# The head of a hybrid retention / delta-rule block: conditioning vectors from TensorE products, and the first two weight tiles multiplied block by block together

**Trace summary.** How to read it: one execution, slowest core, us unless ns; L and a number is a source line. 1 busy time by engine, 2 the same in 40 slices (tenths; PEclk the granted TensorE clock), 3 DMA queues, 4 the chain that set the end, 5 groups by cost and what they waited for, 6 DMA issues and landing times. The chain is left out here.

```text
span 1047.2 us, 17239 instructions; the slowest of 8 cores (1039.4 to 1047.2 us)
## 1 busy us (share of the span) xinstructions
PE 939.0 (90%) x6012; PEld 830.8 (79%) x6012; DVE 702.7 (67%) x1645; ACT 526.3 (50%) x1315; POOL 262.3 (25%) x207
## 2 busy tenths in 40 slices
PE   3285898899999999999999999998898889999997
PEld 3154687688888887888787888887888789999996
DVE  3765868678678677678576566557766576666664
ACT  2243553862644663545664545565353465555452
POOL 0542341220110020100020100113244344444441
PEclk9998898999999999999999999999999989999998
DMA  8699746546534445543334433212222435555551
GB/s 258 201 268 313 247 172 220 175 155 225 160 123 161 156 146 215 158 137 107 120 101 141 124 119 121 81 61 64 82 97 82 142 107 177 180 181 163 181 182 61
DMA packets 60678, 161.38 MB, mean 154 GB/s; under 512 B 5424, under 2 KB 6704, under 8 KB 59952
## 3 DMA queue, kind: packets, MB, share of 16 engines
q1 hardware_dynamic: 55264, 142.97, 42.5%
q10 hardware_dynamic: 5328, 17.30, 5.0%
HBM read 142.43 MB, written 17.83 MB: 153 GB/s over the span
## 5 line engine op out<-in xcount | busy, mean ns | idle before, releaser
L545 PE MATMUL acc<-hT,w 128*128 128x512 f32 (+2 forms) x960 | 359.0, 374 | 25.1 <-POOL hT L1824 13.6
L547 PE MATMUL acc<-hT,w 128*128 128x512 f32 (+2 forms) x960 | 333.5, 347 | 0.0
L546 PE MATMUL acc<-hT,w 128*128 128x512 f32 (+2 forms) x960 | 333.2, 347 | 0.0
L1815 POOL TENSOR_TENSOR w<-raw,w 128x512 fp32r<-128x512 f32 x120 | 161.9, 1352 | 296.2 <-ACT w L877 296.2
L545 PEld LDWEIGHTS acc<-hT,w 128*128 128x128 f32 x960 | 187.0, 195 | 44.8 <-issue 19.5
L547 PEld LDWEIGHTS acc<-hT,w 128*128 128x128 f32 x960 | 186.2, 194 | 23.1
L546 PEld LDWEIGHTS acc<-hT,w 128*128 128x128 f32 x960 | 187.4, 195 | 14.0 <-issue 0.7
L877 ACT ACTIVATE w<-raw 128x512 fp32r<-128x512 f32 x208 | 128.6, 626 | 61.9 <-PE acc L547 32.2
L559 PEld LDWEIGHTS pm<-compact,mixA 128*128 128x128 f32 x512 | 68.4, 198 | 14.5 <-DVE compact L1404 6.9
L1630 DVE TENSOR_TENSOR w<-raw,w 128x512 fp32r<-128x512 f32 x88 | 68.9, 783 | 11.8 <-ACT w L877 11.8
L545 PE MATMUL acc<-hid,w 128*128 128x256 f32 x256 | 73.8, 288 | 2.9 <-DVE xb L1665 2.1
(11 more groups left out here) (258 smaller groups left out, 1654.6 us busy)
## 6 DMA issues: line engine op xcount, KB each, us to landing
raw<-in_w_all SPq DMA_DIRECT2D x104, 512.0 KB, 3.9
w<-w_split SPq DMA_DIRECT2D x96, 512.0 KB, 4.1
w_split<-w SPq DMA_DIRECT2D x32, 512.0 KB, 6.6
late<-in_ada_late ACTq DMA_DIRECT2D x30, 512.0 KB, 4.7
xb<-in_xT SPq DMA_DIRECT2D x4, 2048.0 KB, 12.1
mixA<-in_ada_first SPq DMA_DIRECT2D x12, 512.0 KB, 7.5
mixB<-in_ada_first SPq DMA_DIRECT2D x4, 512.0 KB, 11.2
late<-in_ada_late SPq DMA_DIRECT2D x2, 512.0 KB, 10.3
```

Source lines behind the costliest of these rows:

```text
L545: e.matmul(bank, whi, x[:, 0, :], start=first, stop=False)
L546: e.matmul(bank, whi, x[:, 1, :], start=False, stop=False)
L547: m = e.matmul(bank, wlo, x[:, 0, :], start=False, stop=last)
L1815: e.tensor_tensor(w2[:, 1, local % HALVES, :], raw[:, tile % NRAW, local % 2 * NT:(local % 2 + 1) * NT], w2[:, 0, local % HALVES, :].bitca ...
```

**Timings so far.**

| | before |
|---|---|
| time, median of 3 runs | 1047.3 us |
| time of the profiled execution | 1049.02 us |
| its span, slowest core (all cores 1039.4 to 1047.2) | 1047.2 us |
| TensorE busy | 939.0 us (90%) |
| VectorE / ScalarE / GpSimd busy | 702.7 / 526.3 / 262.3 us |
| granted TensorE clock, mean of the core | 0.975 |
| DMA moved | 161.38 MB, mean 154 GB/s |

**Reference program.**

```python
mod = silu(c) @ ada_w + ada_b                      # c: (1, 1024), ada_w: 1024 x 6144
shift_a, scale_a, gate_a, shift_m, scale_m, gate_m = split(mod, 6)
h = rmsnorm(x, norm_mix_w) * (1 + scale_a) + shift_a      # x: (1, 2048, 1024)
proj = h @ w_in                                    # 1024 x 4104
mixed = token_mix(proj, ...)                       # 4 retention heads, 4 gated delta-rule heads
x = x + gate_a * (mixed @ w_out)
h = rmsnorm(x, norm_mlp_w) * (1 + scale_m) + shift_m
x = x + gate_m * (square(relu(h @ w_ff1)) @ w_ff2)
return rmsnorm(x, norm_final_w)
```

**Patch.** Each conditioning block is now laid out by rows of `ada_w`, and TensorE multiplies its eight 128x128 parts with two equal columns of silu(c) (`scol`), accumulating in a bank; VectorE makes `A1` and `Bm` from that bank in two small steps. The squares of x are added on VectorE and summed by four products instead of 64. x arrives in two halves, the row copy of c (`crow`) later, and the steps of weight tiles 0 and 1 are taken in pairs between the conditioning blocks (`first_products`). The gate weights' splitting moves into the walk, four instead of three x blocks are normed by VectorE, and GpSimd's order is rearranged.

```diff
-HEAD = 3
+HEAD = 4
+TOGETHER = 2
...
-            e.dma_start(crow, c_row).then_inc(S["crow_in"], 16)
-            e.dma_start(xb[:, :, :], xT[0]).then_inc(S["x_in"], 16)
+            e.dma_start(xb[:, 0:4, :], xT[0][:, 0:4, :]).then_inc(S["x_head"], 16)
+            e.dma_start(xb[:, 4:8, :], xT[0][:, 4:8, :]).then_inc(S["x_in"], 16)
...
             load(0)
-            e.dma_start(wg[:, :, :], w_gate).then_inc(S["wg_in"], 16)
             for i in range(2 * KT):
                 if i >= ADA_RING:
                     e.wait_ge(S["ada_used"], i - ADA_RING + 1)
                 e.dma_start(ada_slot(i), ada_first[i]).then_inc(ADASEM[i % ADA_RING], 16)
-            for g in range(1, NRAW):
+                if i == 3:
+                    load(1)
+            for g in range(2, NRAW):
                 load(g)
+            e.dma_start(wg[:, :, :], w_gate).then_inc(S["wg_in"], 16)
+            e.dma_start(crow, c_row).then_inc(S["wg_in"], 16)
             e.dma_start(consts[:, 2:6, :], masks[:, 2:6, :]).then_inc(S["par_in"], 16)
...
-            def dense(d):
+            def dense(d, halves=1):
...
-                if k % 4 == 3:
-                    m.then_inc(S["w_used"], 1)
+                if k % (4 * halves) == 4 * halves - 1:
+                    m.then_inc(S["w_used"], halves)
...
             def column_sums(b):
-                e.wait_ge(S["sq_added"], (KT - 1) * b)
+                e.wait_ge(S["sq_added"], (KT - 1) * (b + 1))
...
-            def first_sums():
-                bC_free("ms_ready", 1)
-                for j in range(KT):
-                    e.wait_ge(S["sq_ready"], j + 1)
-                    for t in range(SUB):
-                        m = e.matmul(pm[:, t, 0:2], sub(first_square(j), t), ones[:, 0:2], start=j == 0, stop=j == KT - 1)
-                m.then_inc(S["colsum_ready"], 1)
+            def conditioning(j):
+
+                if j >= 2:
+                    e.wait_ge(S["mod_ready"], 2 * (j - 1))
+                for i in (2 * j, 2 * j + 1):
+                    e.wait_ge(ADASEM[i % ADA_RING], 16 * (i // ADA_RING + 1))
+                    for k in range(KT):
+                        m = e.matmul((bD, bE)[j % 2][:, i % 2 * 2:i % 2 * 2 + 2], sub(ada_slot(i), k), scol[:, 2 * k:2 * k + 2],
+                                     start=k == 0, stop=k == KT - 1)
+                    m.then_inc(S["ada_used"], 1)
+
+            def first_products(k):
+
+                if k < KT:
+                    dense(k, halves=2)
+                if k > 0:
+                    dense(KT + k - 1, halves=2)
...
-            first_sums()
+            column_sums(0)
+            e.wait_ge(S["silu_c"], 5)
+            conditioning(0)
             row_everywhere(0)
+            conditioning(1)
+            conditioning(2)
+            first_products(0)
+            conditioning(3)
+            first_products(1)
+            first_products(2)
+            for j in range(4, KT):
+                conditioning(j)
+                first_products(j - 1)
+            first_products(KT - 1)
+            first_products(KT)
...
                     for d in steps(w, s):
-                        dense(d)
+                        if d >= TOGETHER * KT:
+                            dense(d)
...
-                        if s == 9:
+                        if s == (9 if b else 12):
                             gate_columns(b)
...
                 cols = slice(DELTA_HEADS[i][0] * P, (DELTA_HEADS[i][-1] + 1) * P)
                 e.activation(osq[:, :, cols], og[:, :, cols], ACT.Square).then_inc(S["own_sq"], 1)
 
-            e.wait_ge(S["crow_in"], 16)
-            e.activation(flat(yc[:, :, :]), crow, ACT.Tanh, scale=0.5).then_inc(S["silu_c"], 1)
             e.wait_ge(S["mod_par_in"], 32)
+            e.activation(scol, ccol, ACT.Tanh, scale=0.5).then_inc(S["silu_c"], 1)
...
             e.wait_ge(S["row_ready"], 1)
             e.activation(row0, bC, ACT.Copy).then_inc(S["row_copied"], 1)
-            e.wait_ge(S["wg_in"], 16)
-            e.activation(wgs[:, 0, :, 0:8], wg[:, :, :], ACT.Copy).then_inc(S["wg_split"], 1)
-            e.activation(wgs[:, 1, :, 0:8], wg[:, :, :], ACT.Copy).then_inc(S["wg_split"], 1)
-            e.activation(wgs[:, 1, :, 8:16], wg[:, :, :], ACT.Copy, scale=0.0).then_inc(S["wg_split"], 1)
             for j in range(KT):
                 modulated(0, j)
                 h_high(0, j)
-            for local in range(2, LEAD):
-                hi(local)
+                if j == 1:
+                    for local in range(2, LEAD):
+                        hi(local)
+            e.wait_ge(S["wg_in"], 32)
+            e.activation(flat(yc[:, :, :]), crow, ACT.Tanh, scale=0.5).then_inc(S["silu_c"], 1)
...
                         h_high(b, j)
                 for s in range(SLOTS):
                     if w == 0 and s == 6:
+                        e.activation(wgs[:, 0, :, 0:8], wg[:, :, :], ACT.Copy).then_inc(S["wg_split"], 1)
+                        e.activation(wgs[:, 1, :, 0:8], wg[:, :, :], ACT.Copy).then_inc(S["wg_split"], 1)
+                        e.activation(wgs[:, 1, :, 8:16], wg[:, :, :], ACT.Copy, scale=0.0).then_inc(S["wg_split"], 1)
...
             def add_square(b, j):
                 e.wait_ge(S["sq_ready"], KT * b + j + 1)
                 if j > 1:
-                    e.wait_ge(S["sq_added"], (KT - 1) * (b - 1) + j - 1)
-                e.tensor_tensor(sqrow, sqrow, sqp[:, j % 2, :], ALU.add).then_inc(S["sq_added"], 1)
+                    e.wait_ge(S["sq_added"], (KT - 1) * b + j - 1)
+                e.tensor_tensor(sqrow, first_square(0) if b == 0 and j == 1 else sqrow,
+                                sqp[:, j % 2, :] if b else first_square(j), ALU.add).then_inc(S["sq_added"], 1)
...
+                if i == 0:
+                    e.wait_ge(S["silu_c"], 6)
+                    e.scalar_tensor_tensor(out=crow, in0=flat(yc[:, :, :]), scalar=one, in1=crow, op0=ALU.add,
+                                           op1=ALU.mult).then_inc(S["silu_c"], 1)
+                    e.wait_ge(S["silu_c"], 7)
...
-            def ada_sum(i):
-
-                j, shift = divmod(i, 2)
-                at = j if shift else KT + j
-                piece = ada_slot(i)
-                e.wait_ge(ADASEM[i % ADA_RING], 16 * (i // ADA_RING + 1))
-                e.tensor_tensor_reduce(out=piece, in0=piece, in1=crow, scale=0.5, scalar=adab[:, at:at + 1], op0=ALU.mult,
-                                       op1=ALU.add, accum_out=mod[:, at:at + 1]).then_inc(S["ada_used"], 1)
-                e.wait_ge(S["ada_used"], i + 1)
-                if shift:
-                    e.tensor_scalar(Bm[:, :, j], realm, mod[:, j:j + 1], None, ALU.mult).then_inc(S["mod_ready"], 1)
-                else:
-                    e.scalar_tensor_tensor(out=A1[:, j:j + 1], in0=mod[:, at:at + 1], scalar=one, in1=nrm[:, j:j + 1],
-                                           op0=ALU.add, op1=ALU.mult).then_inc(S["mod_ready"], 1)
+            def first_mods(j):
+
+                e.wait_ge(S["ada_used"], 2 * j + 2)
+                bank = (bD, bE)[j % 2]
+                e.scalar_tensor_tensor(out=A1[:, j:j + 1], in0=bank[:, 0:1], scalar=scale_bias[:, j:j + 1],
+                                       in1=nrm[:, j:j + 1], op0=ALU.add, op1=ALU.mult).then_inc(S["mod_ready"], 1)
+                e.scalar_tensor_tensor(out=Bm[:, :, j], in0=bank[:, 2:3].to_broadcast([P, SEQ // OWN]), scalar=adab[:, j:j + 1],
+                                       in1=realm, op0=ALU.add, op1=ALU.mult).then_inc(S["mod_ready"], 1)
 
...
-            e.scalar_tensor_tensor(out=crow, in0=flat(yc[:, :, :]), scalar=one, in1=crow, op0=ALU.add,
-                                   op1=ALU.mult).then_inc(S["silu_c"], 1)
+            e.scalar_tensor_tensor(out=scol, in0=scol, scalar=one, in1=ccol, op0=ALU.add, op1=ALU.mult).then_inc(S["silu_c"], 1)
             e.wait_ge(S["silu_c"], 4)
-            e.wait_ge(S["mod_par_in"], 32)
-            for i in range(2 * KT):
-                ada_sum(i)
-                if i == 3:
-                    mean_squares(0)
-                if i == 5:
-                    diagonal(0)
-                if i == 8:
-                    e.wait_ge(S["row_copied"], 1)
-                    for j in range(HEAD):
-                        e.tensor_tensor(xb[:, j, :], xb[:, j, :], bC, ALU.mult).then_inc(S["xn_head"], 1)
-                if i in (11, 13, 15):
-                    h_low(0, i - 10)
-                if i == 6:
-                    e.wait_ge(S["wg_split"], 3)
-                    e.tensor_tensor(wgs[:, 0, :, 8:16], wg[:, :, :], wgs[:, 0, :, 0:8].bitcast(F32), ALU.subtract).then_inc(
-                        S["wg_split"], 1)
-            h_low(0, KT - 1)
+            e.tensor_scalar(scol, scol, 0.5, None, ALU.mult).then_inc(S["silu_c"], 1)
+            after(mark(e.tensor_scalar(scale_bias, adab[:, KT:2 * KT], one, None, ALU.add)))
+            for j in range(1, KT):
+                add_square(0, j)
+            mean_squares(0)
```

(77 more changed lines are left out.)

**Estimate beforehand.** TensorE was taken to limit the start until the last conditioning product at 63.6 us, then full DMA engines, landing the stalled tile at 90.5 us instead of 94: a 3.5 us gain carried to the end, 1043.5 us, range 1037 to 1048.

**Outcome.** The edit cost 2.1% of the run time.

The changed kernel took 1069.74 us (median of 4 runs, 1068.28 to 1070.05) beside 1047.03 us for the kernel before: a ratio of 1.0214, 95% interval 1.0201 to 1.0227. It is 22.7 us slower, where 1043.5 us was forecast with a range of 1037 to 1048. The profiled execution took 1069.5 us; its slowest core spans 1067.7 us (all cores 1059.6 to 1067.7). Ratios and their intervals here are of fast executions alone and medians of all, so the two can differ slightly where a kernel also had slow executions, in which one die shows a lower clock.

A forecast was written before the change was run, and what follows sets the result against it.

The forecast's parts named there:

- the stalled tile: Weight tile ScalarE awaited 11.58 us, until 94.29 us; about 8 MB at 0.3 MB/us would land it at 90.5 us.
- The price of a small product: Conditioning products on TensorE, first 70 us: 0.217 to 0.219 us each, so 128 cost 28 us, 3.5 us per channel block.
- the row of 1/rms: Early in the kernel: estimated at 25 us instead of 36.3, with TensorE the limit from there.
- The seven other blocks: Conditioning channel blocks on TensorE after the row of 1/rms: 24.5 us in all.
- Eleven dense steps: TensorE steps counted with the seven channel blocks: 1.28 us each at slow pace, last conditioning product at 63.6 us.
- small products don't lift TensorE's pace: First 70 us: the 128 small products were expected not to bring TensorE to its faster pace.
- the larger gain of 8 to 9 us: If dense steps between the blocks lift TensorE to its 70 to 80 us pace, 9.87 us for 46 products.
- the stall belongs to the full DMA engines: From 60 us DMA engines are full and cause ScalarE's 11.58 us wait; 3.5 us gained there carries to the end.
- The relief from an emptier queue: Tile 3 and stores start 1.9 us later than 61.74, but behind an empty queue, not one holding 3.3 us.
- The wait of 4.6 us for GpSimd: DMA queue's wait around tile 3 and the split-weight stores; claimed to go.
- The way to a slower kernel: Last conditioning products at 70 us or later, blocks awaiting VectorE's in-order queue: about 1051 us; slower had chance 0.14.
- The starved stretch: First 70 us: TensorE 5.86 of 10 us busy between 50 and 60, conditioning blocks awaiting VectorE's sums, 34.0 us of waits.

**Why the prediction was wrong.**

The main cause of the 22.7 us: the 128 float32 products of conditioning take 47.9 us of TensorE where the prediction gave them 28, and tile 3 and the stores of split weights are queued only behind the last of them. That request moved from 61.74 to 84.15 us. With the sums given back to VectorE and everything else of the change kept, it came at 62.90 us and the kernel took 1.0016 (0.9982 to 1.0051) of the one before; with half of each block's products left out it came at 59.16 us and the ratio was 0.996, against 1.0214 for the full change. The kernel with half of them has 64 products, 28 us at 0.435 us each, which is what the prediction had counted for 128, and its ratio makes 1042.8 us of 1047.0, near the 1043.5 forecast. That it came so near is partly luck: its request was 4.4 us earlier than the 63.6 us forecast, and the way from there to the stalled tile 2.5 us longer.

**The price of a small product: the step that failed.** The prediction divided 6.96 us by the 32 records of the old column-sum row and took 0.217 us for a product. But the old code makes 8 times 4, that is 32 products in all, and the trace of the kernel before has 64 records of them, in rows of 32, of 24 and, last, this one:

```profile
27.77 1.85 PE L588 MATMUL pm<-consts,vnat 128*128 128x2 f32 x8
```

A float32 product of 128x128 weights by two columns leaves two records, each with its own weight load, and costs 0.435 us at the 1.2 GHz level. So a channel block takes 6.96 us and not 3.5, and 128 products at that pace would take 55.7 us and not 28; 47.9 us were measured, as two blocks ran at the faster pace. Each of the two records loads 128x128 weights (load records of 0.333 us, overlapping, 0.217 us apart), which would explain why two columns cost so much; no run separates the loads from the rest. The Trainium skill, "FP8 and Floating Point Precision", section "TensorE Precision Notes", says that true FP32 takes "4 passes through PE array"; the trace shows two records for a product and does not show how the passes lie in them.

**The sum, done again with what was measured.** The prediction had TensorE free at 25 us behind the row of 1/rms. It was free at 28.45, because block 0, which stands ahead of the row, took 6.96 us where 3.5 were counted; on VectorE, too, the row's `diagonal` stands behind block 0's `first_mods`. The seven other blocks took 40.95 us instead of 24.5: five at 6.7 to 6.8 us and two at 3.6 and 3.8. Eleven dense steps took 14.58 us, 14.1 forecast. 28.45 + 40.95 + 14.58 = 83.98 us, against 63.6 forecast; 3.4 of the 20.4 us are block 0's, 16.5 the other blocks' and 0.5 the dense steps'.

**That small products don't lift TensorE's pace** held for the first 55 us and, with all blocks ahead of the dense steps, for all of them (13.79 us for 64 records until 77 us). In the changed kernel two blocks ran at the faster pace, one behind twelve dense products and one behind six. The dense steps between the blocks stayed at 0.43 us a product throughout, so the larger gain of 8 to 9 us, which was forecast for the case that they sped up, had no chance to appear.

**That the stall belongs to the full DMA engines and carries the difference to the end** was right. The two stretches from the request for tile 3 to the stalled weight tile, in the kernel before and in the changed one (busy time of PE, PEld, DVE, ACT and POOL, then clock, DMA share, GB/s):

```profile
61.74:94.29 32.55, 25.88 (x108) 19.23 (x108) 18.43 (x47) 9.03 (x19) 11.11 (x8) 0.99 0.98 279
```

```profile
84.15:113.52 29.37, 24.34 (x90) 16.31 (x90) 19.32 (x48) 9.17 (x21) 10.01 (x6) 0.85 0.98 281
```

The DMA share is 0.98 in both. With half of the products the way took 29.4 us too (59.16 to 88.53). The delay is 22.4 us at the request, 19.2 at the stalled tile and 20.5 at the end of the traced spans. With all conditioning blocks put first, the same products in another order, the request came at 77.11 us and the ratio was 1.016 instead of 1.0214, although TensorE was through the two tiles only 0.3 us earlier. A delay in TensorE's total alone would have gained next to nothing there.

**The relief from an emptier queue was real but smaller than counted.** The forecast had 26.9 us from the request to the stalled tile (63.6 to 90.5), 5.7 us less than the 32.55 before; it took 29.4, which is 3.2 us less. The forecast had about 8 MB at 0.3 MB a us; by the last row it was 8.3 MB at 0.281. The wait of 4.6 us for GpSimd did go: the tile after tile 3 was asked for 1.7 us behind it (85.88) and not 6.3 us (68.02).

**The way to a slower kernel** was named, a last conditioning product at 70 us or later, but with a wrong reason, round trips through a long VectorE queue, and too small a size, 1051 us. Halving the products left the round trips in place and removed the loss.

**The starved stretch was read rightly and its worth wrongly.** TensorE was idle much of the time from 40 to 66 us, but the moved work is not free there, because the ring's slots wait for it: one of VectorE's 16 sums took 1.3 to 2.4 us and gave back a slot, while TensorE needs eight products of 0.435 us, 3.5 us a slot. The queue's waits for slots grew from 34.0 to 47.0 us.

**What to carry to other kernels.**

Before moving sums to TensorE, price one product from the trace as time of the stretch over products in the code, not over records on the page: a float32 product of two columns here is two records and 0.435 us. Then ask what stands queued behind the last of them; here one wait held the next weight tile and all stores, and each microsecond of its delay was 0.8 to 1.1 microseconds of the kernel. Idle time on an engine is only worth something if the moved work ends no later there than it did on the engine it left.

**What the runs showed of the hardware.**

TensorE's pace and the granted clock in the profile's column are two things here. In the changed kernel the column stands at 1.00 up to 55 us while the dense products follow each other by 0.43 us (512 columns, the 1.2 GHz level); in the kernel before, between 66 and 88 us, they follow by 0.23 us, the 2.4 GHz level. The Trainium skill, "TensorE: Matmul & The Clock Gate", section "Part 1: The HAM clock gate (the "warmup" mystery)", gives 426.7 and 215.7 ns for 512 columns at the two levels; the trace agrees with the first and is a little above the second. In the changed kernel the granted clock itself then went down. Stretches of the kernel after:

```profile
50.00:55.00 5.00, 5.00 (x13) 3.94 (x14) 1.05 (x3) 1.72 (x3) 0.00 (x0) 1.00 0.38 118
55.00:59.00 4.00, 4.00 (x35) 3.90 (x33) 0.00 (x0) 0.00 (x0) 0.00 (x0) 0.98 0.22 15
59.00:61.50 2.50, 2.50 (x7) 2.02 (x7) 0.36 (x2) 1.72 (x3) 0.14 (x1) 0.50 0.50 198
61.50:65.50 4.00, 4.00 (x34) 3.90 (x33) 0.00 (x0) 0.00 (x0) 1.13 (x1) 0.90 0.75 208
65.50:68.00 2.50, 2.50 (x9) 1.96 (x8) 0.52 (x3) 1.72 (x3) 0.00 (x0) 0.54 0.98 306
68.00:84.00 16.00, 16.00 (x72) 15.42 (x70) 0.89 (x3) 1.72 (x3) 1.26 (x1) 0.50 0.44 139
```

After 12 dense products in a row (50.07 to 55.33 us) a block ran at the 2.4 GHz level, 3.57 us instead of 6.7; the clock fell to 0.50 behind it, rose again over the next block, and stood at 0.50 from 68 to 84 us although TensorE was never idle. So a TensorE that is busy in the trace all the time is not for that a fast one. In the two blocks at the fast pace a small product costs 0.22 to 0.24 us, which by chance is near the price that the prediction used for the slow one. What exactly makes the clock rise and fall between such blocks was not tried.
